# Gate bounds computed between the value projection and the recurrence, and the norm weight loaded first on its own semaphore

### What does this kernel compute?

```python
def rms_norm(x, w):
    xf = x.astype(jnp.float32)
    y = xf * lax.rsqrt(jnp.mean(xf * xf, axis=-1, keepdims=True) + EPS)
    return (y * w.astype(jnp.float32)).astype(x.dtype)

def mixer_block(u, w_in, lb, hg_norm_w, rel_bias, w_branch_a, w_branch_b, w_out):
    z = u @ w_in
    hq, hf, hi, hg, aq, ak, av, gates = jnp.split(z, SPLIT_POINTS, axis=-1)
    f = jax.nn.sigmoid(hf.astype(jnp.float32))
    g = lb + (1.0 - lb) * f
    log_g = jnp.log(g)
    kk = 1.0 - g
    q = jax.nn.silu(hq.astype(jnp.float32)) * (HG_DK ** -0.5)
    o = hgrn2_scan(to_heads(q, HG_HEADS), to_heads(kk, HG_HEADS),
                   to_heads(hi.astype(jnp.float32), HG_HEADS), to_heads(log_g, HG_HEADS))
    ...

lb_all = jnp.cumsum(jax.nn.softmax(lb_logits.astype(jnp.float32), axis=0), axis=0)   # 2 rows of logits
h = x
h = h + mixer_block(rms_norm(h, norm_mix_w[0]), w_in[0], lb_all[0], ...)
h = h + jnp.square(jax.nn.relu(rms_norm(h, norm_mlp_w[0]) @ w_up[0])) @ w_down[0]
return rms_norm(h, norm_final_w)
```

### Which lines change?

The load of `wcols` is issued first and has a semaphore of its own, `cwl`. ScalarE and VectorE wait for it only ahead of the first eviction, and ScalarE no longer waits for the five small loads before the first tile of x. The difference of the two rows of logits is taken on VectorE after the evictions of tile 15, ScalarE's two exponentials run after the table load that stands between the value stage and the recurrence (the table load for them at the start is gone), and the rest of the bounds' small operations stand behind VectorE's last value eviction.

```diff
             def _(sp):
-                for i, (dst, src) in enumerate(((lbl, lbl_d), (hgw, hgw_d), (wcols, wcols_d), (crep, crep_d), (seen, seen_d))):
+                sp.dma_start(out=wcols, in_=wcols_d).then_inc(cwl.inc(), 16)
+                for i, (dst, src) in enumerate(((lbl, lbl_d), (hgw, hgw_d), (crep, crep_d), (seen, seen_d))):
                     sp.dma_start(out=dst, in_=src).then_inc(cdma.inc(i), 16)
...
             def _(act):
-                act.preload_act_table_set("natural_log_exp_and_others")
-                act.wait_ge(*cdve.at("sub"))
-                act.activation(out=lbw[:, 8:16], in_=lbw[:, 0:8], func=AF.Exp, scale=-1.0).then_inc(cact.inc("e1"), 1)
-                act.wait_ge(*cact.at("e1"))
-                act.activation(out=lbw[:, 0:8], in_=lbw[:, 0:8], func=AF.Exp).then_inc(cact.inc("e2"), 1)
                 act.preload_act_table_set("sqrt_and_others")
                 act.wait_ge(*cdve.at("eps"))
-                act.wait_ge(*cdma.at(4))
...
                 norm_in(0)
                 norm_in(1)
+                act.wait_ge(*cwl.at())
...
                 act.preload_act_table_set("exp_and_others")
+                act.wait_ge(*cdve.at("sub"))
+                act.activation(out=lbw[:, 8:16], in_=lbw[:, 0:8], func=AF.Exp, scale=-1.0).then_inc(cact.inc("e1"), 1)
+                act.wait_ge(*cact.at("e1"))
+                act.activation(out=lbw[:, 0:8], in_=lbw[:, 0:8], func=AF.Exp).then_inc(cact.inc("e2"), 1)
...
             def _(dve):
-                dve.wait_ge(*cdma.at(4))
-                dve.tensor_tensor(out=lbw[:, 0:8], in0=lbl[:, 8:16], in1=lbl[:, 0:8], op=ALU.subtract).then_inc(cdve.inc("sub"), 1)
-                dve.wait_ge(*cact.at("e2"))
...
                 norm_rows(0)
                 norm_rows(1)
+                dve.wait_ge(*cwl.at())
                 for item in FIRST:
...
                         if 1 <= r < 15:
                             norm_rows(r + 1)
+                        elif r == 15:
+                            dve.wait_ge(*cdma.at(3))
+                            dve.tensor_tensor(out=lbw[:, 0:8], in0=lbl[:, 8:16], in1=lbl[:, 0:8], op=ALU.subtract).then_inc(cdve.inc("sub"), 1)
...
+                dve.wait_ge(*cact.at("e2"))
+                dve.tensor_scalar(out=lbw, in0=lbw, scalar1=1.0, scalar2=None, op0=ALU.add).then_inc(cdve.inc("add"), 1)
+                dve.wait_ge(*cdve.at("add"))
+                dve.reciprocal(out=lb[:, 0:8], in_=lbw[:, 0:8]).then_inc(cdve.inc("lb"), 1)
+                dve.reciprocal(out=oml[:, 0:8], in_=lbw[:, 8:16]).then_inc(cdve.inc("oml"), 1)
+                dve.wait_ge(*cdve.at("oml"))
+                dve.tensor_scalar(out=fc1, in0=oml[:, 0:8], scalar1=0.5, scalar2=None, op0=ALU.mult).then_inc(cdve.inc("fc1"), 1)
+                dve.wait_ge(*cdve.at("fc1"))
+                dve.tensor_tensor(out=fc0, in0=lb[:, 0:8], in1=fc1, op=ALU.add).then_inc(cdve.inc("fc0"), 1)
+                dve.tensor_scalar(out=hgwn, in0=hgw, scalar1=-0.5, scalar2=None, op0=ALU.mult).then_inc(cdve.inc("hgwn"), 1)
                 dve.wait_ge(*cpool.at("all"))
                 dve.wait_ge(*n1p.at("V", 15, 3))
...
                     dve.wait_ge(*ra.at("tf", n, 3))
+                    if n == 0:
+                        dve.wait_ge(*cdve.at("hgwn"))
```

More of the change, by code:

```diff
@@ L181, in C @@
             return Count(nc, es, name, known, step)
-        cdma, cpool, cdve, cact = C("cdma", 16), C("cpool"), C("cdve"), C("cact")
+        cwl, cdma, cpool, cdve, cact = C("cwl", 16), C("cdma", 16), C("cpool"), C("cdve"), C("cact")
         xl = [C("xl%d" % i, 16) for i in range(3)]
@@ L1177, in _, with norm_rows @@
                 dve.memset(zero_c, 0.0).then_inc(cdve.inc("zero"), 1)
-                dve.wait_ge(*cdma.at(4))
-                dve.tensor_tensor(out=lbw[:, 0:8], in0=lbl[:, 8:16], in1=lbl[:, 0:8], op=ALU.subtract).then_inc(cdve.inc("sub"), 1)
+                def norm_rows(r):
+                    dve.wait_ge(*n1a.at("sd", r))
+                    dve.reciprocal(out=rstd1[:, r:r + 1], in_=sd1[:, r:r + 1]).then_inc(n1d.inc("r", r), 1)
+                    dve.wait_ge(*n1d.at("r", r))
+                    dve.tensor_scalar(out=xn[r % 2], in0=xt[r % 3], scalar1=rstd1[:, r:r + 1], scalar2=None, op0=ALU.mult).then_inc(n1d.inc("x", r), 1)
+                norm_rows(0)
+                norm_rows(1)
+                dve.wait_ge(*cwl.at())
+                for item in FIRST:
+                    if item[0] == "T":
+                        r = item[1]
+                        dve.wait_ge(*n1p.at("T", r))
+                        dst, t0 = rows_of(r)
+                        for k in range(8, 16):
+                            dve.tensor_scalar(out=dst[:, k, t0:t0 + 128], in0=bf(2 * (r % 2) + 1)[:, (k - 8) * 128:(k - 7) * 128],
+                                              scalar1=wcols[:, k:k + 1], scalar2=None, op0=ALU.mult).then_inc(n1d.inc("ev", r, k), 1)
+                        if 1 <= r < 15:
+                            norm_rows(r + 1)
+                        elif r == 15:
+                            dve.wait_ge(*cdma.at(3))
+                            dve.tensor_tensor(out=lbw[:, 0:8], in0=lbl[:, 8:16], in1=lbl[:, 0:8], op=ALU.subtract).then_inc(cdve.inc("sub"), 1)
+                    elif V_AT[item[1:]] % 2:
+                        r, q = item[1:]
+                        dve.wait_ge(*n1p.at("V", r, q))
+                        dve.tensor_copy(out=Vall[:, 2 * q:2 * q + 2, r, :],
+                                        in_=B[4 + V_AT[r, q] % 4][:, 0:256].rearrange("p (h c) -> p h c", c=128)).then_inc(n1d.inc("V", r, q), 1)
                 dve.wait_ge(*cact.at("e2"))
@@ L1191, in _ @@
                 dve.tensor_scalar(out=hgwn, in0=hgw, scalar1=-0.5, scalar2=None, op0=ALU.mult).then_inc(cdve.inc("hgwn"), 1)
[L1194 to L1216, removed]
                 dve.wait_ge(*cpool.at("all"))
```

### Where does the old version spend its time?

One profiled execution on the slowest core, in us unless ns is written; L12 is line 12 of the kernel. 1 busy time (PEld: TensorE's weight loads), 2 busy tenths in 40 slices (PEclk: granted clock), 3 DMA queues, 4 the chain that ended last, 5 costly groups with the idle time before them and its releaser, 6 DMA issues.

```text
span 2140.2 us, 32925 instructions; the slowest of 8 cores (2135.4 to 2140.2 us)
## 1 busy us (share of the span) xinstructions
PE 1958.7 (92%) x11144; PEld 983.2 (46%) x11144; DVE 1065.9 (50%) x1800; ACT 700.1 (33%) x1221; POOL 96.3 (5%) x183
## 2 busy tenths in 40 slices
PE   4999898989998879999995969999999999999994
PEld 3895444444555444444442424444444444444441
DVE  3444656553333444444421355555555555555557
ACT  4553445442444442222210243222222222222223
POOL 2000000000000000000000000000000000000000
PEclk9999999999999989999998979999999999999997
DMA  8541131423211444444358213444444444444433
GB/s 198 139 118 30 31 60 30 72 38 74 44 40 28 85 71 83 78 85 89 60 96 218 39 22 55 84 79 79 83 86 79 80 79 79 80 80 84 85 78 157
DMA packets 28955, 169.91 MB, mean 79 GB/s; under 512 B 3840, under 2 KB 3840, under 8 KB 15104
## 3 DMA queue, kind: packets, MB, share of 16 engines
q0 software_dynamic: 24480, 146.81, 38.0%
q1 hardware_dynamic: 4320, 21.01, 2.7%
HBM read 289.44 MB, written 8.39 MB: 139 GB/s over the span
## 4 chain that ended last, share of the span: by engine, by line
PE 81%; DVE 6%; DMA 5%; issue 4%; ACT 2%; another core or an unknown queue 1%; DVEq 0%; SPq 0%; ACTq 0%; POOL 0%; POOLq 0%
PE psum L752 27%; PE psum L826 20%; PE psum L518 7%; PE psum L503 7%; PE psum L783 5%; PE psum L485 5%; PE psum L513 4%; PE psum L813 3%; DMA arena<-xw 2%; DMA arena<-w_up 1%; DVE arena L1289 1%; DMA arena<-seen 1%; PE psum L655 1%; PE psum L472 1%
## 5 line engine op out<-in xcount | busy, mean ns | idle before, releaser
L752 PE MATMUL psum<-arena 128*128 128x512 bf16 x2688 | 631.3, 382 | 15.0 <-DVE arena L1423 12.6
L826 PE MATMUL psum<-arena 128*128 128x512 bf16 x2048 | 478.0, 380 | 3.9 <-DMA arena<-w_down 3.9
L1544 DVE TENSOR_TENSOR arena<-arena,psum 128x512 f32<-128x512 f32 x512 | 343.6, 686 | 210.2 <-PE psum L826 205.3
L752 PEld LDWEIGHTS psum<-arena 128*128 128x128 bf16 x2688 | 263.9, 98 | 336.5 <-issue 24.3
L826 PEld LDWEIGHTS psum<-arena 128*128 128x128 bf16 x2048 | 200.8, 98 | 247.0 <-issue 6.6
L503 PE MATMUL psum<-arena 128*128 128x512 bf16 x1024 | 239.9, 390 | 0.0
L518 PE MATMUL psum<-arena 128*128 128x512 bf16 x640 | 147.7, 386 | 14.5 <-ACT arena L1033 9.0
L503 PEld LDWEIGHTS psum<-arena 128*128 128x128 bf16 x1024 | 100.2, 100 | 118.0 <-issue 12.5
L813 PE MATMUL psum<-arena 128*128 128x512 bf16 x512 | 117.3, 391 | 25.6 <-DVE arena L1505 23.8
L783 PE MATMUL psum<-arena 128*128 128x512 bf16 x512 | 120.9, 379 | 1.3 <-ACT arena L1044 1.3
L485 PE MATMUL psum<-arena 128*128 128x256 bf16 x1024 | 116.7, 276 | 1.2 <-ACT arena L878 1.2
(11 more groups left out here) (173 smaller groups left out, 1674.4 us busy)
## 6 DMA issues: line engine op xcount, KB each, us to landing
arena<-w_up POOLq DMA_DIRECT2D x32, 1024.0 KB, 12.2
arena<-w_down POOLq DMA_DIRECT2D x64, 512.0 KB, 6.7
arena<-xw POOLq DMA_DIRECT2D x16, 1024.0 KB, 7.9
arena<-w_gate POOLq DMA_DIRECT2D x16, 1024.0 KB, 10.1
arena<-w_rec POOLq DMA_DIRECT2D x8, 1536.0 KB, 12.9
arena<-w_qk POOLq DMA_DIRECT2D x8, 1024.0 KB, 10.2
arena<-w_br POOLq DMA_DIRECT2D x16, 512.0 KB, 7.5
arena<-w_out POOLq DMA_DIRECT2D x4, 2048.0 KB, 27.5
```

The costliest lines, as they stand in the source:

```text
L752: ins = pe.matmul(bank, lhsT=lhs[:, k, :], rhs=rhs[:, k, :], start=first and k == 0, stop=k == 7, skip_group_check=not first)
L826: ins = pe.matmul(B[5 + n % 3], lhsT=hid[fb % 2][:, k, tt * 128:(tt + 1) * 128], rhs=wdn[cg][:, k, :], start=k == 0, stop=k == 3)
L1544: dve.tensor_tensor(out=hv, in0=hv, in1=B[5 + DOWN_AT[fb, tt, cg] % 3], op=ALU.add).then_inc(md.inc("d", fb, tt, cg), 1)
```

### What were the times without the change?

| | before |
|---|---|
| time, median of 3 | 2142.36 us (2141.63 to 2145.73) |
| profiled execution, its own time | 2141.98 us |
| its span, slowest core (core 1) | 2140.2 us |
| spans of the cores | 2135.4 to 2140.2 us |
| TensorE busy | 1958.7 us (92%) |
| VectorE busy | 1065.9 us (50%) |
| ScalarE busy | 700.1 us (33%) |
| TensorE busy in 0 to 14 us / 14 to 30 / 30 to 60 / 60 to 110 | 0 / 1.86 / 26.21 / 48.67 us |
| DMA share of the same stretches | 0.75 / 0.85 / 0.90 / 0.52 |
| granted TensorE clock from 30 to 60 us | 0.94 |

### Did it help?

New time over old: 0.9966, so close to no change.

The changed kernel takes 2136.24 us (median of 7) against 2142.46 us before (median of 7): ratio 0.9966, 95% interval 0.9951 to 0.9981. In a second comparison on one chip it took 2134.85 us (2134.45 to 2135.06), ratio 0.9951, interval 0.9936 to 0.9965. The ratios put the gain at 7.3 and 10.5 us.

A forecast was written before the change was run, and what follows sets the result against it. Small loads hold the start, then large loads, then nearly gapless TensorE. A gain of at most 12.5 us at w1's products, 2 us off for the lower clock, gave about 10 us: 2132.5 us forecast, range 2127 to 2138.

The forecast's parts named there:

- First squares at 8 to 11 us, first transposition 4 us later: Start of the kernel: first squares run at about 8 to 11 us, first transpositions some 4 us later.
- The norm weight won't hold the first evictions: First evictions: `wcols`, landed 7.9 us after issue even as third load, will not hold them; the large loads will.
- First products at about 18 us, set by the first weight block: Value stage, first products: they start at about 18 us, with the first weight block w0.
- The second block's products at 27 us at best, a lead of at most 12.5 us: Products with w1: from 39.50 us to at best 27 us, gaining at most 12.5 us, not 14.
- The 26 us for the five loads: Large loads at the start: the 5 MB of x0, x1, w0, x2, w1 are complete at about 26 us.
- The load of x tile 3 lands about 30 us, so its transposition moves by 10 to 12 us: Value stage, tile 3: x3 queues directly behind w1, lands about 30 us; transposition 3 moves by some 10 to 12 us.
- 2 us off for products at the lower clock: Early products on TensorE: 2 us taken off the gain for running at the lower clock after a sparse start.
- The bounds cost nothing at their new place: Start of the recurrence: bounds need about 2 us, while ScalarE waits 3.57 us and VectorE 14.07 us; no cost.
- Behind it everything moves rigidly: Behind the bounds' new place: everything moves rigidly with TensorE, which is 92% busy.
- Loads that compete could make it slower: Start: earlier x loads delay w1 and w2, TensorE stalls and restarts at low clock: 2147 us; chance of slower 0.03.

### Why was the prediction right in its mechanism and too early in its loads?

The main cause of the gain: the first norm no longer waits for five small loads and the gate bounds behind them. In the kernel before, the last small load, 0.5 KB, was issued at 2.91 us and landed at 20.6 us, as the chain of waits of its slowest core has it (start, duration, what), while the first x tile was there at 9.7 us:

```profile
2.91 17.72 DMA arena<-seen
```

With only that wait put back in the changed kernel, the recurrence started at 161.5 us on the mean core; without it at 155.1; before, with the bounds behind the wait, at 163.9. So 6.4 of the 8.7 us are the wait, and 2.3 us, by subtraction, the bounds' operations and the table load behind it. The 8.7 us reach the end, the mean of the cores' spans falling by 8.4 us.

- *First squares at 8 to 11 us, first transposition 4 us later.* Right: 8.51 and 12.72 us.
- *The norm weight won't hold the first evictions.* Right: it landed 1.8 us after its issue.
- *First products at about 18 us, set by the first weight block.* Right in what sets them, too early in the time: the block landed at 19.25 us on the slowest core and the products began at 19.60 us, and on all eight cores they began 0.35 us behind the landing (20.3 us on the mean core). The forecast went by the bytes that all queues had moved together; in the kernel before, the same block had landed only at 20.4 us.
- *The second block's products at 27 us at best, a lead of at most 12.5 us.* The bound held, and the cause was right: the block landed at 28.48 us and the products began at 28.83 us, a lead of 10.7 us. The 26 us for the five loads was read too early, by taking 5 MB for what are five loads of 1.05 MB; the slices add up to that at 27.3 us, and the block itself had landed at 28.9 us in the kernel before.
- *The load of x tile 3 lands about 30 us, so its transposition moves by 10 to 12 us.* This is the mis-sized term. The load landed at 31.62 us, 18.5 us after its issue and behind three others of 1 MB each, and the transposition moved by 9.9 us on the slowest core and by 9.0 on the mean of all eight. It began 4.9 us after that landing on seven of the eight cores, so the queue of large loads set it. With the second weight block not loaded, it came 1.7 us sooner, and the way to it from the transposition of tile 2 took 7.7 us as before the change, instead of 9.9.
- *2 us off for products at the lower clock.* Too much. Before, one core in eight had a stretch of 3.4 us at 1.2 GHz ahead of the recurrence, after it seven had one or two. On three of these it fell ahead of tile 3's transposition, where a load was waited for anyway. On the slowest core the products between the transpositions of tiles 2 and 3 took 7.03 us, against 5.40 on cores without such a stretch, but they were done at 35.86 us and tile 3 was scaled only at 36.18 us. One core, with 6.8 us at 1.2 GHz, began that transposition 0.9 us late, which is 0.1 us on the mean. On the other four it fell at that transposition or just behind it, and from there to the transposition of tile 4 the mean core needed 7.9 us against 7.6. With the first evictions made to wait for all small loads, no core had such a stretch, and the recurrence started at the same 155.0 us. The two errors, a tile 3 put too early and a clock priced too high, have opposite signs; that 10 us was forecast where 8.7 was found at the recurrence is in part luck.
- *The bounds cost nothing at their new place.* Right: 154.43 to 156.2 us, in time in which nobody waits for either engine, and 14.8 us from the first recurrent product to the first reader in both kernels. More than that: with the bounds back at the very start but waiting only for their own loads the kernel took 2133.38 to 2134.82 us beside 2134.85 us. Their place doesn't matter.
- *Behind it everything moves rigidly.* Right: 1974.3 us before and 1974.5 after from the mean start of the recurrence to the mean end.
- *Loads that compete could make it slower.* They did queue (4.6 of 13.6 us of lead lost between the first and the fourth transposition), and stretches at 1.2 GHz followed on seven cores, but these cost the mean core only some tenths of a us.

The time lay in the range, 2136.24 us for 2132.5 forecast. Of the missing 3.7 us, 1.3 us are the two mis-sized terms (8.7 for 10 at the recurrence). The rest is of the size by which the slowest core stands now more, now less above the mean (2.1 us in the trace before, 3.5 after); two comparisons gave 7.3 and 10.5 us by their ratios, and 8.7 us lies between them.

Why half a KB takes 17.7 us shows in the landings. In both kernels and on all eight cores the third small load landed 0.2 to 0.8 us behind the first x tile, the fourth 0.2 to 0.6 us behind the second x tile, and the fifth 0.2 to 0.6 us behind the first weight block. So each small load from the third on came in with a load of 1 MB, whatever its own size. The DMA view of the kernel before, 0 to 50 us, has the packets, MB and share of each queue:

```profile
q0 software_dynamic: 1284, 9.43, 81.3%
q1 hardware_dynamic: 720, 0.03, 1.1%
```

The five small loads are 144 packets each, and 1 MB of the large ones is about as many (1.05 MB at 7.3 KB a packet: 143). The Trainium skill, page "DMA: Bandwidth & Descriptors", section "Queues, rings and completion order", states that each DMA engine takes turns between the queues that have work for it, a packet at a time. By that rule a small load is as slow as a large one of as many packets beside it, and the trace agrees, with the landings above. A small load of fewer packets wasn't tried.

### What carries over to other kernels?

Look for the engine that waits on one semaphore for several loads, and ask which of them its first work really needs: here 0.5 KB that the first work doesn't need held the whole kernel for 11 us after the first x tile had landed. Then read when each large load lands, in the order of issue, and not only what all queues have moved by then, since a lead at the head of a kernel is cut to what the queue delivers. Here the lead that was left behind the last load on the path was carried to the end. For a kernel on many cores compare the mean over the cores as well: it showed 8.4 us where two comparisons of the slowest core gave 7.3 and 10.5.

### What did the runs show of the hardware?

- Beside large loads, tiny loads on SyncE's queue land one after another, from the third on 4.0 to 6.7 us apart on the slowest core of either kernel, each 0.2 us behind a load of 1 MB: 16 KB took 1.8 us when it was first, and 7.9 us when it was third; 0.5 KB 6.6 us as third and 16.5 us as fifth.
- A wait for a load can stand under another engine's name: in the changed kernel TensorE's wait for the first weight block was put down to VectorE or ScalarE, and only the landing, 0.35 us ahead of the product on all eight cores, shows it.
- The table load of 1.28 us was followed at once by the next activation: in the kernel before, the activation ahead of it ended at 21.51 us, the table load began at 21.52 and the square at 22.82. The Trainium skill, page "ScalarE: Activation LUTs", section "What ACT_TABLE_LOAD costs", puts a drain of about 1380 ns on top of about 1283 ns for the load; the load's own time agrees, but no such drain shows between the load and the square here, and the measurement decides.
- On the slowest core of either kernel the first two sets of 16 transpositions took 1.86 or 1.87 us each and the third 1.05 us, though the granted clock read 0.98 to 1.00 in the stretches of 10 us in which those first sets ran.
